# Halves of squares added on VectorE, residual turned by transposition, two heads' meta probabilities turned at once

**Profile.** The page is one execution under the profiler, slowest core; times in us unless marked ns, Lnnn a source line. Parts: engine busy times, 40 slices in busy tenths (PEclk is TensorE's granted clock), DMA queues, the critical chain, the costliest instruction groups (busy, mean ns, idle before and its releaser), DMA issues.

```text
span 1312.7 us, 24508 instructions
## 1 busy us (share of the span) xinstructions
PE 1287.1 (98%) x8567; PEld 1145.5 (87%) x8567; DVE 993.2 (76%) x1842; ACT 732.8 (56%) x1324; POOL 130.2 (10%) x201
## 2 busy tenths in 40 slices
PE   6999999999999999999999999999999999999997
PEld 6999998789999999999989899999988858888886
DVE  6888777968777788777776759777776566877774
ACT  5555555766555556555564646555565544555553
POOL 2421002310000000000011202000004400000000
PEclk8999999999999999999999999999999999999999
DMA  9998655626666647666659537666648302666650
GB/s 257 280 263 263 191 183 150 156 86 193 205 186 185 189 145 225 192 188 186 185 160 242 177 116 228 206 184 186 186 125 218 112 29 80 193 192 185 184 174 32
DMA packets 295469, 233.59 MB, mean 178 GB/s; under 512 B 13164, under 2 KB 270516, under 8 KB 295408
## 3 DMA queue, kind: packets, MB, share of 16 engines
q1 hardware_dynamic: 288432, 214.07, 55.4%
q0 software_dynamic: 6688, 18.60, 5.7%
q10 hardware_dynamic: 288, 0.10, 0.0%
HBM read 229.79 MB, written 7.55 MB: 181 GB/s over the span
## 4 chain that ended last, share of the span: by engine, by line
PE 94%; DVE 3%; ACT 2%; issue 1%; DMA 0%; POOL 0%; ACTq 0%; POOLq 0%; DVEq 0%
PE gu L1967 44%; PE y L1979 16%; PE y L2055 4%; PE gu L2343 4%; PE y L2021 3%; PE gu L1946 2%; PE gu L2168 2%; PE y L2002 2%; PE gu L2002 2%; PE gu L2137 2%; PE gu L2457 1%; PE y L2381 1%; PE gu L2358 1%; PE y L2370 1%; PE gu L2196 1%; DVE sb_w_lo L1331 1%
## 5 line engine op out<-in xcount | busy, mean ns | idle before, releaser
L1967 PE MATMUL gu<-sb_act_t,sb_w_hi 128*128 128x512 f32 x1680 | 587.9, 394 | 0.0
L1331 DVE TENSOR_TENSOR sb_w_lo<-sb_w_raw,sb_w_hi 128x1024 fp32r<-128x1024 f32 (+1 forms) x405 | 494.5, 1225 | 92.7 <-ACT sb_w_hi L889 86.4
L889 ACT ACTIVATE sb_w_hi<-sb_w_raw 128x1024 fp32r<-128x1024 f32 (+1 forms) x405 | 423.9, 1052 | 65.3 <-PE y L1979 29.3
L1967 PE MATMUL gu<-sb_act_t,sb_w_lo 128*128 128x256 f32 x1680 | 434.7, 279 | 0.0
L1967 PEld LDWEIGHTS gu<-sb_act_t,sb_w_hi 128*128 128x128 f32 x1680 | 307.4, 188 | 55.3
L1967 PEld LDWEIGHTS gu<-sb_act_t,sb_w_lo 128*128 128x128 f32 x1680 | 316.2, 188 | 14.9
L1979 PE MATMUL y<-sb_hid_t,sb_w_hi 128*128 128x256 f32 x1216 | 218.5, 280 | 0.0
L951 ACT ACTIVATE sb_work<-gu 128x256 f32<-128x256 f32 x220 | 83.7, 381 | 240.7 <-PE gu L1967 232.7
L1979 PEld LDWEIGHTS y<-sb_hid_t,sb_w_hi 128*128 128x128 f32 x1216 | 190.7, 188 | 3.5
L1979 PE MATMUL y<-sb_hid_t,sb_w_lo 128*128 128x256 f32 x608 | 170.2, 280 | 0.0
L1454 DVE TENSOR_TENSOR sb_work<-gu,sb_work 128x256 f32<-128x256 f32 x220 | 92.7, 423 | 96.5 <-ACT sb_work L951 96.5
(11 more groups left out here) (334 smaller groups left out, 1667.6 us busy)
## 6 DMA issues: line engine op xcount, KB each, us to landing
sb_w_raw<-in_ffn_w_gate SPq DMA_DIRECT2D x88, 512.0 KB, 3.9
sb_w_raw<-in_ffn_w_up SPq DMA_DIRECT2D x88, 512.0 KB, 3.9
sb_w_raw<-in_ffn_w_down SPq DMA_DIRECT2D x88, 512.0 KB, 3.7
sb_w_raw<-in_odd_w_qkv SPq DMA_DIRECT2D x24, 512.0 KB, 5.1
sb_w_raw<-in_w_gate SPq DMA_DIRECT2D x22, 512.0 KB, 3.9
sb_w_raw<-in_w_up SPq DMA_DIRECT2D x22, 512.0 KB, 3.9
sb_w_raw<-in_w_down SPq DMA_DIRECT2D x22, 512.0 KB, 3.7
sb_w_raw<-in_even_w_in SPq DMA_DIRECT2D x12, 512.0 KB, 3.8
```

The lines of the kernel that those rows point to most:

```text
L889: nc.scalar.activation(w_hi[:, slot, 0:w], w_raw[:, slot, 0:w], ACT.Copy).then_inc(hi_done, 1)
L1331: nc.vector.tensor_tensor(w_lo[:, slot, 0:w], w_raw[:, slot, 0:w], w_hi[:, slot, 0:w].bitcast(F32), ALU.subtract).then_inc(lo_done, 1)
L1967: ins = nc.tensor.matmul(gu[:, b, w, 0:width], part[:, s, cols], act_t[:, k, 0:width], start=(k == 0 and i == 0), stop=(k == KT - 1 and i ...
```

**Starting point.**

| what | value |
|---|---|
| time of the profiled execution, its span | 1314.5 us, 1312.7 us |
| TensorE matmul busy | 1287.1 us (98%) |
| VectorE busy | 993.2 us (76%) |
| ScalarE busy | 732.8 us (56%) |
| TensorE's longest waits | 6.4 us for the first constants, 4.0 us for the activation's first low part, 1.9 us for a query copy |
| granted TensorE clock, 14 to 17, 17 to 20, 20 to 23 us | 0.50, 0.51, 1.00 |
| chain of waits, share of TensorE | 94% |

**Computes.**

```python
def rms_norm(x, g):
    xf = x.astype(jnp.float32)
    y = xf * lax.rsqrt(jnp.mean(xf * xf, axis=-1, keepdims=True) + EPS)
    return (y * g.astype(jnp.float32)).astype(x.dtype)

def swiglu(h, w_gate, w_up, w_down):
    return (jax.nn.silu(h @ w_gate) * (h @ w_up)) @ w_down
...
    for layer in range(DEPTH):
        i = layer // 2
        h = rms_norm(x, ffn1_norm[layer])
        x = x + 0.5 * swiglu(h, ffn1_w_gate[layer], ffn1_w_up[layer], ffn1_w_down[layer])
        h = rms_norm(x, mix_norm[layer])
        if layer % 2 == 0:
            x = x + even_mixer(h, even_w_in[i], a_q_norm[i], a_k_norm[i], b_sink[i],
                               even_w_out[i], rope1, rope_axial)
        else:
            x = x + odd_mixer(h, odd_w_qkv[i], c_rel_bias[i], odd_w_out[i], rows)
        h = rms_norm(x, ffn2_norm[layer])
        x = x + 0.5 * swiglu(h, ffn2_w_gate[layer], ffn2_w_up[layer], ffn2_w_down[layer])
    return rms_norm(x, final_norm)
```

**Change tried.** VectorE and GpSimd add the two halves of the accumulated squares, so that `column_sums` needs one product for each 128 tokens. `add_x` is done with `is_transpose`. In the second mixer the meta probabilities of a head pair are normalised into a small tile of their own, and one transposition for each 128 tokens turns those of both heads. The first network has its own opening order, and VectorE makes the first activation's low parts around the weight splits in another order. The last rows finish one bank earlier than the other, and the last norm is done in halves on two engines. In the even and the second mixer the places of weight splits, query copies and a few TensorE steps are changed. The diff is cut to its core.

```diff
@@ -406,6 +406,8 @@
         minus_half = small[:, 222:223]
+        last_means = small[:, 214:216]
+        meta_prob = small[:, 512:640].rearrange("p (b h t c) -> p b h t c", b=2, h=2, t=TT)
         lam_in = small[:, 224:352]
@@ -601,10 +605,13 @@
                         n += 1
-            for t in range(TT):
-                sp.wait_ge(xn_ready, t + 1)
-                sp.dma_start(out[0, t * P:(t + 1) * P, :], xn[:, t, :]).then_inc(stored, 16)
-            sp.wait_ge(stored, 16 * TT)
+            sp.wait_ge(xn_ready, 1)
+            sp.dma_start(out[0, 0:P, :], xn[:, 0, :]).then_inc(stored, 16)
+            sp.wait_ge(high_ready, 1)
+            sp.dma_start(out[0, P:2 * P, 512:1024], xn[:, 1, 512:1024]).then_inc(stored, 16)
+            sp.wait_ge(low_ready, 1)
+            sp.dma_start(out[0, P:2 * P, 0:512], xn[:, 1, 0:512]).then_inc(stored, 16)
+            sp.wait_ge(stored, 16 * 3)
@@ -625,7 +632,8 @@
                 pool.wait_ge(inner_squares, 4)
-                nc.gpsimd.tensor_tensor(acc, acc, inner_sq[:, 3, :], ALU.add).then_inc(inner_added, 1)
+                chain(nc.gpsimd.tensor_tensor(acc, acc, inner_sq[:, 3, :], ALU.add))
+                nc.gpsimd.tensor_tensor(acc[:, 0:SEQ], acc[:, 0:SEQ], acc[:, SEQ:2 * SEQ], ALU.add).then_inc(inner_added, 1)
@@ -904,9 +915,8 @@
                         nc.scalar.activation(act_t[:, k, 0:SEQ], x[:, k, :], ACT.Copy, scale=gain_t[:, g + k:g + k + 1]).then_inc(h_hi, 1)
-                    if j == 0 and b == 1:
-                        split_any(0)
-                        split_any(1)
+                    if j == 0 and b < 2:
+                        split_any(b)
                     if j > 0:
@@ -936,14 +946,17 @@
-                for t in range(TT):
-                    if t == 0:
-                        act.wait_ge(y_first, 1)
-                    else:
-                        act.wait_ge(block_used, BLOCKS)
-                    c = RSTD_COL[FINAL] + t
-                    nc.scalar.activation(xn[:, t, :], y[:, 2 * t:2 * t + 2, :].rearrange("p h c -> p (h c)"), ACT.Square,
-                                         accum_out=sq_sum[:, c:c + 1]).then_inc(out_squares, 1)
+                c = RSTD_COL[FINAL]
+                act.wait_ge(y_first, 1)
+                nc.scalar.activation(xn[:, 0, :], y[:, 0:2, :].rearrange("p h c -> p (h c)"), ACT.Square,
+                                     accum_out=sq_sum[:, c:c + 1]).then_inc(out_squares, 1)
+                act.wait_ge(y_first, 2)
+                nc.scalar.activation(inner_sq[:, 0, :], y[:, 2, :], ACT.Square, scale=D ** -0.5, accum_out=last_means[:, 0:1]).then_inc(last_squares, 1)
+                act.wait_ge(block_used, BLOCKS)
+                nc.scalar.activation(inner_sq[:, 1, :], y[:, 3, :], ACT.Square, scale=D ** -0.5, accum_out=last_means[:, 1:2]).then_inc(last_squares, 1)
+                act.wait_ge(out_rstd, 2)
+                act.wait_ge(last_gained, 1)
+                nc.scalar.activation(xn[:, 1, 0:512], xn[:, 1, 0:512], ACT.Copy, scale=rstd[:, c + 1:c + 2]).then_inc(low_ready, 1)
@@ -1291,8 +1304,8 @@
             meta_v = meta_t[:, 0:KT * 4 * META].rearrange("p (k d s c) -> p k d s c", k=KT, d=2, s=2)
+            act.dma_start(const[:, 0:P], a["const"][:, 0:P]).then_inc(ident_loaded, 16)
             act.dma_start(gain_rows[0:2 * KT, :], a["ffn1_norm"].rearrange("l (k p) -> (l k) p", p=P)).then_inc(gain_rows_loaded, 16)
-            act.dma_start(const[:, 0:P], a["const"][:, 0:P]).then_inc(ident_loaded, 16)
             for at, name in ((1, "mix_norm"), (2, "ffn2_norm")):
@@ -1376,12 +1389,15 @@
                 if j == 0:
-                    for b in range(4):
-                        to_x(0, b, scale)
+                    to_x(0, 0, scale)
+                    to_x(0, 1, scale)
+                    to_lo(0, 0)
+                    to_x(0, 2, scale)
+                    to_x(0, 3, scale)
+                    for b in range(1, 4):
+                        to_lo(0, b)
                     split_lo(0, 0)
                     split_lo(1, 1)
-                    for b in range(4):
-                        to_lo(0, b)
                     return
@@ -1400,7 +1416,8 @@
                 dve.wait_ge(squares, 4 * i + 4)
-                nc.vector.tensor_tensor(acc, acc, x_sq[:, 3, :], ALU.add).then_inc(sums_added, 1)
+                chain(nc.vector.tensor_tensor(acc, acc, x_sq[:, 3, :], ALU.add))
+                nc.vector.tensor_tensor(acc[:, 0:SEQ], acc[:, 0:SEQ], acc[:, SEQ:2 * SEQ], ALU.add).then_inc(sums_added, 1)
@@ -1442,11 +1459,17 @@
                 dve.wait_ge(last_gain_loaded, 16)
-                for t in range(TT):
-                    dve.wait_ge(out_rstd, t + 1)
-                    c = RSTD_COL[FINAL] + t
-                    nc.vector.scalar_tensor_tensor(out=xn[:, t, :], in0=y[:, 2 * t:2 * t + 2, :].rearrange("p h c -> p (h c)"),
-                                                   scalar=rstd[:, c:c + 1], in1=gain_last, op0=ALU.mult, op1=ALU.mult).then_inc(xn_ready, 1)
+                c = RSTD_COL[FINAL]
+                dve.wait_ge(out_rstd, 1)
+                nc.vector.scalar_tensor_tensor(out=xn[:, 0, :], in0=y[:, 0:2, :].rearrange("p h c -> p (h c)"),
+                                               scalar=rstd[:, c:c + 1], in1=gain_last, op0=ALU.mult, op1=ALU.mult).then_inc(xn_ready, 1)
+                for h in range(2):
+                    cols = slice(h * 512, (h + 1) * 512)
+                    dve.wait_ge(last_squares, h + 1)
+                    nc.vector.tensor_tensor(xn[:, 1, cols], y[:, 2 + h, :], gain_last[:, cols], ALU.mult).then_inc(last_gained, 1)
+                dve.wait_ge(out_rstd, 2)
+                dve.wait_ge(last_gained, 2)
+                nc.vector.tensor_scalar(xn[:, 1, 512:1024], xn[:, 1, 512:1024], rstd[:, c + 1:c + 2], None, ALU.mult).then_inc(high_ready, 1)
@@ -1612,13 +1633,15 @@
                     if j + 3 <= PAIRS:
-                        split(j + 6)
+                        split(j + 4 + min(j, 2))
                     if j + 1 < PAIRS:
...
                     pair_lo(EVEN_U[2 * j + 1])
+                    if j < 2:
+                        split(2 * j + 5)
                     if j + 3 == PAIRS:
@@ -1682,13 +1705,13 @@
                     copy_second_probs(j)
-                    if j + 1 < len(SECOND_PAIRS):
-                        for un in SECOND_PAIRS[j + 1]:
-                            normalise(un)
                     if j == 2:
...
                         chunk_out(4, n0)
+                    if j + 1 < len(SECOND_PAIRS):
+                        for un in SECOND_PAIRS[j + 1]:
+                            normalise(un)
                     if j < 4:
@@ -1744,6 +1767,9 @@
                 chain(nc.vector.reciprocal(p_rcp[:, b, :], p_sum[:, b, :]))
+                if un.u in META_PROB:
+                    chain(nc.vector.tensor_tensor(meta_prob[:, META_PROB[un.u], un.out[1], :, :], prob[:, b, :, META_AT:META_AT + META],
+                                                  p_rcp[:, b, :][:, :, None].broadcast_to([P, TT, META]), ALU.mult))
                 if un.diff and un.diff[1]:
@@ -1924,9 +1950,8 @@
                     for t in range(TT):
-                        for c in range(2):
-                            ins = nc.tensor.matmul(y[:, 0, s * TT + t:s * TT + t + 1], sq_acc[:, s, c * SEQ + t * P:c * SEQ + (t + 1) * P],
-                                                   ones[:, 0:1], start=(c == 0), stop=(c == 1))
+                        ins = nc.tensor.matmul(y[:, 0, s * TT + t:s * TT + t + 1], sq_acc[:, s, t * P:(t + 1) * P],
+                                               ones[:, 0:1], start=True, stop=True)
                 ins.then_inc(sums_made, 1)
@@ -1947,6 +1972,18 @@
                             ins.then_inc(block_used, 1)
...
+            def opening_tile():
...
+                for k, w in [(0, 0), (1, 0), (0, 1), (1, 1)] + [(k, w) for k in range(2, KT) for w in range(2)]:
+                    pe.wait_ge(h_split, k + 1)
+                    pe.wait_ge(hi_done, w + 1)
+                    nc.tensor.matmul(gu[:, 0, w, :], w_hi[:, w, k * P:(k + 1) * P], act_t[:, k, :], start=(k == 0), stop=False)
+                for w in range(2):
+                    pe.wait_ge(lo_done, w + 1)
+                    for k in range(KT):
+                        ins = nc.tensor.matmul(gu[:, 0, w, 0:SEQ], w_lo[:, w, k * P:(k + 1) * P], act_t[:, k, 0:SEQ], start=False, stop=(k == KT - 1))
+                    ins.then_inc(block_used, 1)
@@ -2036,13 +2073,17 @@
                         for i, (lhs, part) in enumerate(((lhs_hi, w_hi), (lhs_hi, w_lo), (lhs_lo, w_hi))):
-                            for h in range(2):
+                            for h in range(2 if t == 0 else 1):
                                 ins = nc.tensor.matmul(y[:, 2 * t + h, :], lhs[:, tok], part[:, s, h * 512:(h + 1) * 512],
                                                        start=False, stop=(last and i == 2), skip_group_check=True)
```

(64 more changed lines are left out.)

2 lines of the change are left out of this document (removed).

**Effect.** Faster: a run takes 1.0% less time than it did.

| | before | after |
|---|---|---|
| median | 1317.85 us (1314.53 to 1320.26, 4 runs) | 1303.14 us (1299.06 to 1304.67, 4 runs) |
| ratio to before | 1 | 0.9895, 95% interval 0.9874 to 0.9916 |
| profiled execution, its span | 1314.5 us, 1312.7 us | 1304.67 us, 1302.6 us |
| TensorE matmul busy | 1287.1 us | 1276.8 us |
| VectorE busy | 993.2 us | 996.7 us |

A forecast was written before the change was run, and what follows sets the result against it. TensorE was taken to bound the kernel, busy 1287.1 of 1312.7 us. The terms, 2.5 + 3.8 + 1.8 + 1.5 + 1.4 + 1.5 = 12.5 us, led from 1318.2 to 1305.7; predicted 1306 us, range 1300 to 1313.

The forecast's parts named there:

- the opening: Start of the kernel: first product near 10.8 instead of 14.09 us; of 3.3 us, 2.5 counted.
- the column sums: In the norms: half of 72 matmul records taking 8.6 us go, 3.8 us; nothing counted for VectorE's added columns.
- the residual: Residual addition on TensorE: 32 records taking 3.7 us become 16 when turned as transpositions, saving 1.8 us.
- the meta probabilities: Second head's 24 records, 4.7 us, go; VectorE and ScalarE partly hold TensorE there, so 1.5 us counted.
- the tail: After TensorE ends: squares and last scaling halve, -0.5 and -0.8 us; with smaller stores 1.4 us counted.
- the mixers' order: Reordered mixers: removes perhaps 1.5 us of the waits for query copies.
- The forecast's way to a slower kernel: Mixers: new VectorE steps delay weight splits, TensorE waits about 1 us in some twenty steps; 1325 us in all.

**Why the prediction was right in the total, and where its steps were not.**

It was forecast that the kernel gets faster by 12.5 us, to 1306 us (range 1300 to 1313), from the opening, the column sums, the residual, the meta probabilities, the tail and the mixers' order. It took 1303.14 us, 14.7 us less than before (ratio 0.9895, 0.9874 to 0.9916). The frame held: TensorE is busy for 98% of the span before and after, and what was taken from it came off the end. **The main cause of the outcome is the second mixer**: with its new order and the joint turning of the meta probabilities alone, put into the kernel before, the kernel took 0.9948 of its time (0.9922 to 0.9974), 6.9 us less (3.4 to 10.3). Stretch by stretch in the traces these two are worth 5.8 us, about two fifths of the whole gain. That the total came close is in part luck: terms that were too small and terms that were too large offset each other.

- **The mixers' order: forecast 1.5 us, measured 4.3.** This is the step that failed most. Only waits for query copies were counted, without what follows from them. In the second mixer TensorE waited 1.87 us for a scaled query copy that stood behind a normalisation in VectorE's list; undoing that one order cost 3.78 us, of which 1.47 are a fall of the clock behind the wait (a projection of 24 products took 4.59 instead of 3.12 us). Before and after each have one fall in the second mixer, behind different waits, so 2.3 us are counted here. In the even mixer the stretch went from 96.76 to 94.29 us; 0.45 of it are the column sums, about 2.0 the order and the moved steps, as TensorE's waits in it fell from 3.9 to 2.2 us. No run undoes the even mixer's order by itself.
- **Meta probabilities: forecast 1.5 us, measured 3.5 to 4.0.** The mechanism was right, one transposition for two heads and one engine's time against another's waits, and the size was off. TensorE's turning fell from 1.06 to 0.22 us for each of six pairs, 5.0 us. It was assumed that the softmax steps on VectorE and ScalarE would take most of it back; new waits of 1.00, 0.59 and 0.58 us did appear, yet with the old turning put back the mixer grew by 3.97 us. From before to the run with only the order undone the figure is 3.5, once the falls of the clock (one in the first, two in the second, about 1.5 us each) and the 0.9 us of the column sums are taken off: 125.58 - 0.9 - 1.5 = 123.2 against 122.64 - 3.0 = 119.6.
- **Column sums: forecast 3.8 us, measured about 3.4.** The forecast took half of 8.6 us, which is 4.3 and not 3.8. Each norm's sums take 0.50 instead of 0.95 us, the second mixer's 0.95 instead of 1.84. With them undone most stretches grew by 0.45 to 0.55 us, the second mixer by 0.9 us with the falls of the clock set aside, but one stretch only by 0.09 us. Counting nothing for VectorE's added step was wrong in the opening, where TensorE waited 1.32 us until that step ended, and 0.86 us without it: there the step took back what the shorter sums saved.
- **Opening: forecast 2.5 us, measured 0.9 to 1.7.** The first product came 3.7 us earlier (10.37 instead of 14.09 us), and the products came faster than assumed (0.24 us each). Then TensorE met its next inputs too early: 1.32 us for the sums, 0.47 us for a remainder, and a stretch at half clock from 20 to 24 us. The opening's order undone alone cost 0.9 us; 1.7 us is what it gives together with the first norm's shorter sums.
- **Residual: forecast 1.8 us, measured 1.75** (168.84 to 167.09 us). This step was right.
- **Tail: forecast 1.4 us, measured 0.2.** The last values are ready 0.8 us sooner after TensorE's end, against 1.3 forecast for the two halvings: the squares fell from 1.02 to 0.60 us, but the last scaling only from 1.28 to 0.72 us, ScalarE's half being the longer. The end then comes 0.6 us later behind the values, where two stores now stand in a row; that the second store is the cause is argued, and no run tests it.

These sum to about 2.0 + 2.3 + 3.5 + 3.4 + 1.7 + 1.75 + 0.2 = 14.9 us (even mixer, second mixer's order, meta probabilities, column sums, opening, residual, tail), against 14.7 measured, with an interval from 11.1 to 16.6 us. The two profiled spans differ by only 10.1 us, because the profiled execution of after lost 4.9 us near 80 us, 3.13 us of it standing still and the rest at half clock, and that of before did not: a VectorE subtraction of 1.23 us took 4.17 us while GpSimd added masks for 4.08 us, behind a weight block that took 19.8 us to land. With GpSimd's addition left out, the changed kernel took 1297.98 to 1298.93 us in all executions, against 1299.06 to 1304.67 us with it. Both are needed, the late block and the addition: over eight profiled executions the block took 11.8 to 13.2 us where TensorE did not wait, 16.4, 17.3 and 19.8 us where it waited 0.35, 1.62 and 3.13 us, and 17.6 us without a wait where the addition was cut. The kernel before spreads as much, from 1313.28 to 1319.24 us in one set of 10, and so does the changed kernel with the old opening (1300.42 to 1305.55 us), so the standstill is not shown to be a cost of the change. That the longer executions of the kernel before have the same cause is argued from the spread, and not seen in a trace of its own. Whether the new opening makes a late block more frequent stays open: with the old opening the block took 11.8, 12.4 and 13.2 us, with the new one 13.1 to 19.8 us in five.

The forecast's way to a slower kernel, VectorE's new steps delaying the weight splits behind them, did not show: apart from the one place near 80 us, TensorE waited for a remainder once, for 0.47 us in the opening.

**What to carry to other kernels.**

Where one engine is busy for nearly the whole span, price an instruction that leaves it at its spacing in that engine's timeline, and then look for what the engine waits for next: here 5.0 us of turning gave 3.5 to 4, and 3.7 us in the opening gave at most 1.7. A wait of TensorE can cost about 1.5 us more in clock, so removing one of 1.9 us is worth between 1.9 and 3.4 us. Compare two kernels stretch by stretch at the starts of the same instructions, and not by two spans, since one loss of 4.9 us in one execution hides a third of a gain. Where single executions of one kernel differ by more than the gain that is looked for, look for a long GpSimd instruction beside VectorE's work on the path to TensorE.

**What the runs showed of the hardware.**

- The falls of the clock are all of one size. In the profiled executions each fall that follows a wait in the body of a kernel sums to 1.70 or 1.71 us (one minus the granted clock, over stretches of 1 us), after waits between 0.5 and 3.1 us. The time that it costs is about 1.5 us: 4.59 instead of 3.12 us for one projection, 98.28 instead of 96.76 us for the even mixer of the kernel before with and without a fall in it, and 1.5 us between two traces of the changed kernel, with and without the mask additions, behind the same wait of 0.88 us. Whether one follows is not fixed by the wait: 0.88 us at the same instruction had one behind it in after and in two of the runs above and none in three others, and 1.62 us near 79 us in the run with the meta probabilities undone had none. The Trainium skill's page "TensorE: Matmul & The Clock Gate", section "What's actually happening", gives two states, at 1.2 and at 2.4 GHz; the stretches agree, with 0.50 and 1.00 in all stretches but those that hold an edge.
- A long GpSimd addition held the VectorE instruction that started beside it with two inputs in SBUF until the addition ended. In the seven profiled executions that have the mask additions, one VectorE instruction that takes 0.42 or 1.23 us elsewhere took 3.85 to 4.30 us beside GpSimd's first one (4.07 to 4.43 us), and one took 2.88 to 5.12 us beside the second (4.06 to 4.94 us). An instruction with one input in PSUM took its 0.42 us beside them in three of these executions. Beside the first addition TensorE then stood still for 3.13 us in one of them, 1.62 in another, 0.35 in a third, and not at all in the rest; beside the second it never did.
- In the opening the granted clock can read 1.00 where products run at half pace. In the run with the opening undone it reads 1.00 from 13 to 23 us, while a product of 512 columns and one of 256 took 0.64 us together until 18.5 us and 0.35 us behind:

```profile
13.00:15.00 2.00, 1.60 (x5) 1.41 (x6) 2.00 (x6) 2.00 (x5) 0.00 (x0) 1.00 1.08 337
15.00:17.00 2.00, 2.00 (x8) 1.71 (x7) 1.97 (x5) 2.00 (x5) 0.00 (x0) 1.00 1.20 290
```

```profile
14.20 0.63 PE L1969 MATMUL gu<-sb_act_t,sb_w_hi 128*128 128x512 f32 x1
...
14.84 0.63 PE L1969 MATMUL gu<-sb_act_t,sb_w_hi 128*128 128x512 f32 x1
...
19.01 0.40 PE L1969 MATMUL gu<-sb_act_t,sb_w_hi 128*128 128x512 f32 x1
...
19.36 0.39 PE L1969 MATMUL gu<-sb_act_t,sb_w_hi 128*128 128x512 f32 x1
```

  There the spacing of the products is the better measure of the clock.
